# First layer opened by feature quarters: modulation chunks in column halves, X by tiles, the first projection chunk in four loads

## The chip, the cores and the metric

The kernel runs on one core of one Trainium2 chip. The metric is the device time of one execution in microseconds, the median of the runs. A core has TensorE (PE, matrix products), VectorE (DVE), ScalarE (ACT), GpSimd (POOL), and SyncE (SP), which issues most loads; 16 DMA engines move data from HBM into the on-chip memory. PE writes into eight banks.

## What is computed

A small mixed network over 256 tokens of width 1024 (and 256 context tokens): two layers of a conditioned transformer block with an expert-choice feed-forward of 16 experts, and then two layers of another kind. All weights are float32 and are read once, 639 MB in all. Only the opening of the first layer is touched by the change:

```python
silu_c, silu_cc = jax.nn.silu(c), jax.nn.silu(c_ctx)[None, :]
m_lat = jnp.split((silu_c @ mod_w[0] + mod_b[0])[:, None, :], 6, axis=-1)
m_ctx = jnp.split((silu_cc @ mod_w[0] + mod_b[0])[:, None, :], 6, axis=-1)
h_lat = rms_norm(x_lat, norm1_g[0]) * (1 + m_lat[1]) + m_lat[0]
h_ctx = rms_norm(x_ctx, norm1_g[0]) * (1 + m_ctx[1]) + m_ctx[0]
z_lat, z_ctx = h_lat @ w_in, h_ctx @ w_in        # even_mixer
```

The first product that uses tokens, `z = h @ w_in`, needs the normed X, turned so that features lie on partitions, times a column of (1 + scale) plus a column of shift per feature. Scale and shift come out of the modulation product with `mod_w`, which needs no tokens at all.

## The kernel before, in words

**Weights as a stream.** The host lays all weights out as chunks of 128 x 4096 floats (2 MB) in the order of their use. On the chip they go through a ring of six slots. SP issues one load per chunk (L961); from the second chunk of a slot on, it waits until PE has used the chunk that was there (`slot_free`, raised by PE's next product that signals nothing else). SP's queue is in order, so everything behind a waiting load waits as well. A table (`_chunks`) gives the slots: modulation chunks (mod 0, 2) go to slots 4 and 5, (mod 1, 3) to 2 and 3, projection chunks (evz 2) and (evz 3) to 0 and 1, later modulation chunks c = 4 to 11 by `MOD_SLOTS` to 4, 2, 3, 4, 2, 3, 2, 3. After the sixth of these, (mod 9), comes (evz 1).

**Modulation.** Chunk c of `mod_w[0]` holds 512 output columns for all 1024 inputs, as 8 feature blocks k. `mod_chunk` (L1160) makes for each k four products, one for each group q of 32 output rows of a bank: 32 products, each of 32 rows and 128 columns, with the conditioning vectors `sc` as the fixed operand. A product in float32 shows as two rows of the trace, so a chunk shows as x64. DVE adds the bias into `mrow` (L2492). Chunks 0 and 1 are the shift of the first norm, 2 and 3 its scale; even chunks serve features 0 to 511, odd chunks 512 to 1023. `early_cols(cc)` turns the rows of one half of the features into columns on PE, and DVE puts the norm's gain on them (L2511, L2512).

**Tokens.** ACT takes the squares of X tile by tile (4 tiles of 128 tokens), DVE scales, PE turns them into banks `n1_0` (`norm`, L1067), and `norm_split(half, ...)` multiplies by the columns (ACT even k L1978, DVE odd k L2462), and then splits each block into a high part (ACT L1931) and a low part (DVE L2468) for three-product matmuls. Weights of the projection are split in the same way, piece by piece (`z_split`; ACT L1931, DVE L2483), two pieces ahead.

**The order of the first stage** is written out by hand as slots p = 0 to 47, one projection piece (one k of one chunk) each: `z_product` of 12 matmuls of 512 columns (256 in the chunk evz 3). Tables hang other work behind a piece. Before, PE does: seven turns of each X tile, chunks (mod 0) and (mod 2) whole, columns of features 0 to 511, three filler products (`stay_busy`), then piece 0, piece 1 with (mod 1), piece 2 with (mod 3), the second columns and the eighth turn, and (mod 4, 5, ...) behind pieces 4, 6, 7, 9, 10, 11, 14, 15:

```python
MODS_FIRST, MODS_NEXT, COLUMNS_NEXT = (0, 2), {1: (0, 1), 2: (0, 3)}, 2
EV_MODS = {**MODS_NEXT, **dict(zip((4, 6, 7, 9, 10, 11, 14, 15), ((0, c) for c in range(4, 12)))), ...
```

From p = 13 on, attention runs beside the pieces: scores on PE, their maximum on DVE (L2722), exponentials on ACT (L2094), division on DVE (L2707). DVE takes the add of a modulation chunk ahead of the next scores. POOL issues two loads (attention windows and gating weights) when piece 2 has been used.

## Time and profile before

| | |
|---|---|
| median of 3 runs | 2226.4 us (2224.8 to 2227.12) |
| the profiled execution, its own time | 2228.55 us |
| its span | 2226.4 us |
| PE busy | 1974.1 us, 89% |
| DVE / ACT busy | 997.3 us, 45% / 753.9 us, 34% |
| mean granted PE clock | 0.963 of full speed |
| HBM read | 639.27 MB, 288 GB/s over the span |
| chain that ended last | PE 62%, DMA 29%, DVE 4%, ACT 3%, issue 2% |

Busy time says how much an engine worked; the chain says what the end waited for. An engine at 89% over the span can still be idle in the stretch that counts, and the share of the queues is an average of stretches in which the load sets the pace and of others where the queue waits for a free slot. Times are counted from the start of the span.

### The profile page before, as it was taken

To read this page: it belongs to the slowest core of one execution; us is meant where nothing else is said; L and a number is where in the kernel's file an instruction comes from. 1 tells how busy PE (TensorE), PEld (TensorE's weight loads), DVE (VectorE), ACT (ScalarE), POOL (GpSimd) and SP (SyncE) were. 2 spreads that over 40 slices of the span, in tenths; PEclk is the share of its full clock that TensorE was granted. 3 is DMA by queue.
4 is the path that set the end of the run, shared out by engine and by line. 5 is a ranking of instruction groups with operands and counts; after the bars stand their busy time and mean duration, and the time that the engine had idled before them with its cause. 6 is when DMAs were issued, how large, how long until landed. Compare 5 with 4: busy or idle time off the path is not lost.

```text
span 2226.4 us, 38074 instructions
## 1 busy us (share of the span) xinstructions
PE 1974.1 (89%) x16484; PEld 1473.4 (66%) x16484; DVE 997.3 (45%) x1892; ACT 753.9 (34%) x1337; POOL 26.0 (1%) x49
## 2 busy tenths in 40 slices
PE   6999999989897998866666659999999999999998
PEld 5777765444543666644444436778888888888887
DVE  3445522212221655411111105665677766567776
ACT  3344400000000655200000004655555456555544
POOL 0000100000000001100000000000000000000000
PEclk9999999999999999988887879999999999999999
DMA  9868579999999635899999997434545543356551
GB/s 390 361 233 343 219 281 427 427 427 427 427 428 424 245 133 225 327 426 427 426 426 427 426 426 292 152 123 180 217 175 189 193 172 140 126 189 222 190 192 68
DMA packets 50164, 642.76 MB, mean 289 GB/s; under 512 B 5920, under 2 KB 6192, under 8 KB 11600
## 3 DMA queue, kind: packets, MB, share of 16 engines
q1 hardware_dynamic: 45808, 620.36, 69.2%
q0 software_dynamic: 4192, 19.98, 2.4%
q8 instruction: 132, 2.16, 0.4%
q14 instruction: 32, 0.26, 0.0%
HBM read 639.27 MB, written 1.05 MB: 288 GB/s over the span
## 4 chain that ended last, share of the span: by engine, by line
PE 62%; DMA 29%; DVE 4%; ACT 3%; issue 2%; SPq 0%; DVEq 0%; ACTq 0%
PE bank L1059 59%; DMA ring<-in_stream 29%; PE bank L1067 3%; ACT ring L2094 0%; DVE weights_low L3018 0%; DVE ring L2722 0%; DVE statistics L2924 0%; ACT arena L1931 0%; ACT tokens_high_low L2289 0%; DVE arena L3119 0%; ACT weights_high L1931 0%; ACT arena L2220 0%; ACT arena L2251 0%; DVE arena L2597 0%; DVE tokens_low L2832 0%
## 5 line engine op out<-in xcount | busy, mean ns | idle before, releaser
L1059 PE MATMUL bank<-ring,arena 128*32 128x128 f32 (+4 forms) x7532 | 596.1, 379 | 198.9 <-DMA ring<-in_stream 193.2
L1059 PEld LDWEIGHTS bank<-ring,arena 128*32 128x32 f32 (+1 forms) x7532 | 358.9, 135 | 406.9 <-DMA ring<-in_stream 202.8
L3018 DVE TENSOR_TENSOR weights_low<-ring,weights_high 128x1024 fp32r<-128x1024 f32 (+2 forms) x284 | 338.2, 1193 | 243.8 <-ACT weights_high L1931 242.9
L1931 ACT ACTIVATE weights_high<-ring 128x1024 fp32r<-128x1024 f32 (+2 forms) x284 | 293.4, 1036 | 249.5 <-PE bank L1059 248.8
L1059 PE MATMUL bank<-weights_high,tokens_high_low 128*128 128x512 f32 x928 | 302.5, 397 | 0.0
L2055 ACT ACTIVATE arena<-bank 128x256 f32<-128x256 f32 (+1 forms) x64 | 21.1, 330 | 578.0 <-PE bank L1059 578.0
L2641 DVE TENSOR_TENSOR arena<-arena,bank 128x256 f32<-128x256 f32 (+1 forms) x64 | 22.7, 354 | 433.4 <-PE bank L1059 433.4
L1059 PEld LDWEIGHTS bank<-weights_high,tokens_high_low 128*128 128x128 f32 x928 | 174.2, 188 | 42.3 <-issue 6.1
L1931 ACT ACTIVATE arena<-bank 128x256 f32<-128x256 f32 (+7 forms) x217 | 86.8, 426 | 322.5 <-PE bank L1067 287.4
L2651 DVE TENSOR_TENSOR arena<-bank,arena 32x512 f32<-32x512 f32 (+1 forms) x128 | 70.9, 554 | 251.1 <-PE bank L1059 249.6
L1059 PE MATMUL bank<-weights_low,tokens_high_low 128*128 128x512 f32 x464 | 181.0, 390 | 0.0
L1059 PE MATMUL bank<-tokens_high_low,weights_high 128*128 128x512 f32 x512 | 178.7, 398 | 0.8 <-DVE weights_low L3018 0.8
L1059 PE MATMUL bank<-arena 128*128 128x128 f32 (+8 forms) x1064 | 151.9, 345 | 3.6 <-issue 2.1
L1059 PE MATMUL bank<-tokens_high_low,weights_low 128*128 128x256 f32 x512 | 133.3, 281 | 0.0
L1059 PEld LDWEIGHTS bank<-arena 128*128 128x128 f32 (+4 forms) x1064 | 100.5, 171 | 46.8 <-issue 38.7
L1059 PE MATMUL bank<-weights_high,hidden_high 128*128 128x512 f32 x320 | 124.7, 390 | 0.0
L1059 PE MATMUL bank<-weights_high,hidden_low 128*128 128x512 f32 x320 | 124.5, 389 | 0.0
L1059 PE MATMUL bank<-weights_low,hidden_high 128*128 128x512 f32 x320 | 124.5, 389 | 0.0
L1059 PEld LDWEIGHTS bank<-tokens_high_low,weights_high 128*128 128x128 f32 x512 | 93.0, 188 | 19.3 <-issue 1.4
L1067 PEld LDWEIGHTS bank<-base,arena 128*128 128x128 f32 (+1 forms) x496 | 59.9, 146 | 65.3 <-issue 50.6
L1059 PEld LDWEIGHTS bank<-tokens_high_low,weights_low 128*128 128x128 f32 x512 | 96.7, 189 | 5.7
L1067 PE MATMUL bank<-base,arena 128*128 128x128 f32 (+1 forms) x496 | 81.2, 292 | 20.6 <-DVE arena L2440 17.5
(291 smaller groups left out, 2356.9 us busy)
## 6 DMA issues: line engine op xcount, KB each, us to landing
ring<-in_stream SPq DMA_DIRECT2D x288, 2048.0 KB, 19.8
ring<-in_stream SPq DMA_DIRECT2D x24, 512.0 KB, 9.4
arena<-in_stream POOLq DMA_DIRECT2D x10, 1024.0 KB, 7.7
arena<-in_stream POOLq DMA_DIRECT2D x15, 256.0 KB, 8.8
x<-in_x_in SPq DMA_DIRECT2D x1, 2048.0 KB, 10.5
x<-in_stream POOLq DMA_DIRECT2D x1, 1024.0 KB, 17.2
arena<-in_stream POOLq DMA_DIRECT2D x2, 512.0 KB, 9.3
arena<-in_gains POOLq DMA_DIRECT2D x2, 512.0 KB, 9.1
```

The costliest lines, as they stand in the source:

```text
L1059: ins = pe.matmul(o, lhsT, rhs, start=start, stop=stop)
L1067: ins = pe.transpose(o, in_, base[0:n, IDENT:IDENT + n])
L1931: ins = act.activation(o, i, ACT.Copy)
L2055: act.activation(moe_sil[:, c, 0:width], bank(moe, (g, e, f"a{c}"))[:, 0:width], ACT.Silu)\
L2641: dve.tensor_tensor(moe_g[:, c, 0:width], moe_sil[:, c, 0:width], bank(moe, (g, e, f"b{c}"))[:, 0:width], ALU.mult)\
L2651: ins = dve.tensor_tensor(moe_yst[rows_of, s, cols], bank(moe, (g, e, "y"))[at:at + CAP, 0:yw], bc[rows_of, s if streams == 2 else 1, cols ...
L3018: dve.tensor_tensor(dst, whole, high.bitcast(F32), ALU.subtract).then_inc(sig, 1)
```

## The change

1. **Modulation in halves.** Chunks 0 to 3 are loaded as column halves (128 x 8 x 256: 1 KB runs instead of 16 KB), and `mod_half(c, h)` makes 16 products, for q = 2h and 2h + 1. Bank 7 takes all halves in turn. `early_cols(cc, h)` gives the columns of a quarter of the features (256), so it is run four times: once ahead of piece 0, and behind pieces 0, 2 and 4.
2. **X by tiles**, four loads of 512 KB; the constants `small` behind the first two halves.
3. **(evz 2) in four loads** of two feature blocks, between the halves; (evz 3) as the half of a chunk that holds data.
4. **Turns:** five of each X tile at the opening, keys 5 and 6 behind piece 1, key 7 behind piece 4. Banks 2 and 3 stay free, and piece 0 waits for its banks one by one.
5. **Weights of pieces 0 and 1 are split** ahead of, and between, the tokens' work in `norm_split`.
6. **Tables:** (mod 4 to 6) move from behind pieces 4, 6, 7 to 6, 7, 8, and (mod 7) stays behind 9; slots change.

```diff
-MODS_FIRST, MODS_NEXT, COLUMNS_NEXT = (0, 2), {1: (0, 1), 2: (0, 3)}, 2
-EV_MODS = {**MODS_NEXT, **dict(zip((4, 6, 7, 9, 10, 11, 14, 15), ((0, c) for c in range(4, 12)))),
+MODS_EARLY = ((0, 2), (1, 3))
+EARLY_AT = {0: (0, 1), 2: (1, 0), 4: (1, 1)}
+LATE_TURNS = {1: (5, 6), 4: (7,)}
+EV_MODS = {**dict(zip((6, 7, 8, 9, 10, 11, 14, 15), ((0, c) for c in range(4, 12)))),
...
-            stage("n1_0", range(KD - 1))
...
+            for k, bank in enumerate((0, 1, 4, 5, 6, 4, 5, 6)):
+                BANK_OF["n1_0", k], TURN_OF["n1_0", k] = bank, turns[bank]
+                turns[bank] += 1
+            for cc, h in ((0, 0), *EARLY_AT.values()):
+                stage("modh", [(c, h) for c in MODS_EARLY[cc]], LAST_BANK)
+                stage("modcol0", [("early", cc, h)], LAST_BANK)
...
-EARLY_SLOTS = ((4, 5), (2, 3))
-MOD_SLOTS = (4, 2, 3, 4, 2, 3, 2, 3) + (2, 3) * 6
+EARLY_SLOTS = ((4, 3), (2, 4))
+MOD_SLOTS = (3, 2, 4, 3, 2, 3, 2, 3) + (2, 3) * 6
...
-            for dst, src, name in ((sc, ccols, "c_in"), (base, base_c, "base_in"), (small, small_c, "small_in"), (X, x_in, "x_in")):
-                sp.dma_start(dst[:], src).then_inc(sem(name), 16)
+            def load_half(c, h):
+                n = CHUNK_AT["mod0", c]
+                s = slot_of(n)
+                if loads_of(n) > 1 and h == 0:
+                    sp.wait_ge(slot_free[s], freed_for(n, 0))
+                cols = slice(h * NCOL // 2, (h + 1) * NCOL // 2)
+                sp.dma_start(ring[:, s, :].rearrange("p (k n) -> p k n", k=KD)[:, :, cols],
+                             stream[n].rearrange("p (k n) -> p k n", k=KD)[:, :, cols])\
+                    .then_inc(sem(f"half_of{n}") if h else slot_loaded[s], 16)
...
+            for t in range(2 * TT):
+                load(X[:, t, :], x_in[:, t, :], f"x_in{t}")
...
-            for n in range(N_CHUNKS):
+            load_half(0, 0)
+            load_half(2, 0)
+            load(small[:], small_c, "small_in")
+            load_rows(("evz", EVZ_ORDER[0]), 0, 2)
+            load_half(0, 1)
+            load_half(2, 1)
+            for first in range(2, KD, 2):
+                load_rows(("evz", EVZ_ORDER[0]), first, first + 2)
+            for h in range(2):
+                for c in MODS_EARLY[1]:
+                    load_half(c, h)
...
+            def mod_half(c, h):
...
+                b.vacant("modh", (c, h))
+                w = chunk("mod0", c).rearrange("p (k n) -> p k n", k=KD)
+                for k in range(KD):
+                    for q in (2 * h, 2 * h + 1):
+                        mm(bank("modh", (c, h))[32 * q:32 * q + 32, 0:P], sc[:, k, :], w[:, k, q * P:(q + 1) * P], k == 0, k == KD - 1,
+                           fills("modh", (c, h)) if k == KD - 1 and q % 2 else None)
+                if h:
+                    used("mod0", c)
...
-            norm("n1_0", xn4, 4, sem("xn"), 4, range(KD - 1))
-            for c in MODS_FIRST:
-                mod_chunk(0, c)
-            b.drained("mod0", MODS_FIRST[-1])
-            early_cols(0)
-            stay_busy("mod0", MODS_NEXT[min(MODS_NEXT)][1], 3, slice(0, 512))
+            norm("n1_0", xn4, 4, sem("xn"), 4, range(5))
+            mod_half(0, 0)
+            stay_busy("modh", (2, 0), 1, slice(0, 512))
+            mod_half(2, 0)
+            early_cols(0, 0)
+            stay_busy("modh", (0, 1), 2, slice(0, 512))
...
+                if p in EARLY_AT:
+                    cc, h = EARLY_AT[p]
+                    for c in MODS_EARLY[cc]:
+                        mod_half(c, h)
+                    early_cols(cc, h)
+                if p in LATE_TURNS:
+                    norm("n1_0", xn4, 4, sem("xn"), 4, LATE_TURNS[p])
```

The order on PE from the end of X's turns to piece 0, before (silu_c is `sc`; base holds the identity; evz_high, evz_low and tokens4_high, tokens4_low are the split operands):

```order
L1059 MATMUL bank7<-ring,silu_c 32x128 [waits slot_loaded4]
L1059 MATMUL bank7<-ring,silu_c 32x128 x31
L1059 MATMUL bank7<-ring,silu_c 32x128 [waits drained7,slot_loaded5]
L1059 MATMUL bank7<-ring,silu_c 32x128 x31
L1067 MATMUL bank7<-base,arena 128x128 [waits drained7]
L1067 MATMUL bank7<-base,arena 128x128
L1059 MATMUL bank7<-base 128x512 [waits drained7]
L1059 MATMUL bank7<-base 128x512 x2
```

The same place now:

```order
L1094 MATMUL bank7<-ring,silu_c 32x128 [waits slot_loaded4]
L1094 MATMUL bank7<-ring,silu_c 32x128 x15
L1094 MATMUL bank7<-base 128x512 [waits drained7]
L1094 MATMUL bank7<-ring,silu_c 32x128 [waits drained7,slot_loaded3]
L1094 MATMUL bank7<-ring,silu_c 32x128 x15
L1102 MATMUL bank7<-base,arena 128x128 [waits drained7]
L1102 MATMUL bank7<-base,arena 128x128
L1094 MATMUL bank7<-base 128x512 [waits drained7]
L1094 MATMUL bank7<-base 128x512
L1094 MATMUL bank0<-evz_high0_60,tokens4_high_58 128x512 [waits drained0,z_tok_lo,z_w_lo]
```

Each chunk has become a half of 16 products, with one filler product between the two and two behind the turns. On PE between piece 0 and piece 1, where nothing stood before, there is now:

```order
L1094 MATMUL bank7<-ring,silu_c 32x128 [waits drained7,half_of0]
L1094 MATMUL bank7<-ring,silu_c 32x128 x15
L1094 MATMUL bank7<-ring,silu_c 32x128 [waits drained7,half_of1]
L1094 MATMUL bank7<-ring,silu_c 32x128 x15
L1102 MATMUL bank7<-base,arena 128x128 [waits drained7]
L1102 MATMUL bank7<-base,arena 128x128
L1094 MATMUL bank0<-evz_high1_62,tokens4_high_58 128x512 [waits z_tok_lo,z_w_lo]
```

The second halves of (mod 0) and (mod 2) stand there with their column turns, and `drained7` is DVE's add of the half before. SP's queue from (mod 4) on, before; the rows are (mod 4, 5, 6, 7, 8, 9), (evz 1), (mod 10):

```order
L961 DMA ring<-in_stream 128x4096 [waits slot_free4]
L961 DMA ring<-in_stream 128x4096 [waits slot_free2]
L961 DMA ring<-in_stream 128x4096 [waits slot_free3]
L961 DMA ring<-in_stream 128x4096 [waits slot_free4]
L961 DMA ring<-in_stream 128x4096 [waits slot_free2]
L961 DMA ring<-in_stream 128x4096 [waits slot_free3]
L961 DMA ring<-in_stream 128x4096 [waits slot_free0]
L961 DMA ring<-in_stream 128x4096 [waits slot_free2]
```

And now, first the four halves of (mod 1) and (mod 3) and (evz 3), then (mod 4) to (mod 9) and (evz 1):

```order
L959 DMA ring<-in_stream 128x8x256
L959 DMA ring<-in_stream 128x8x256 [waits slot_free4]
L959 DMA ring<-in_stream 128x8x256 x2
L966 DMA ring<-in_stream 128x2048
L996 DMA ring<-in_stream 128x4096 [waits slot_free3]
L996 DMA ring<-in_stream 128x4096 [waits slot_free2]
L996 DMA ring<-in_stream 128x4096 [waits slot_free4]
L996 DMA ring<-in_stream 128x4096 [waits slot_free3]
L996 DMA ring<-in_stream 128x4096 [waits slot_free2]
L996 DMA ring<-in_stream 128x4096 [waits slot_free3]
L996 DMA ring<-in_stream 128x4096 [waits slot_free0]
```

(mod 9) waits for slot 3 in both. Before, slot 3 held (mod 6); now it holds (mod 7). The first half of (mod 3) waits for slot 4, which (mod 0) leaves with its second half.

## Rows read from the trace of the kernel before

**Rows 1.** The page: span, and the queues' busy share in 40 slices.
```profile
span 2226.4 us, 38074 instructions
...
DMA  9868579999999635899999997434545543356551
```

**Rows 2.** Chain of waits, 0 to 120 us: start, length, what.
```profile
4.24 19.86 DMA ring<-in_stream
...
31.69 12.44 PE bank L1059 x164
...
46.05 29.83 PE bank L1059 x428
...
83.35 0.69 DVE ring L2722
```

**Rows 3.** Windows: stretch, length, busy of five engines, clock, DMA share, GB/s.
```profile
200.00:250.00 50.00, 49.05 (x304) 40.91 (x304) 23.35 (x50) 16.77 (x29) 1.08 (x2) 1.00 0.69 273
```

**Rows 4.** DMA issues at 2.1, 3.9, 4.2 and 128.7 us: KB, us to landing.
```profile
x<-in_x_in SPq DMA_DIRECT2D x1, 2048.0 KB, 10.5
ring<-in_stream SPq DMA_DIRECT2D x1, 2048.0 KB, 15.4
ring<-in_stream SPq DMA_DIRECT2D x1, 2048.0 KB, 19.9
ring<-in_stream SPq DMA_DIRECT2D x1, 2048.0 KB, 7.5
```

**Rows 5.** Windows again: the 1 KB runs of the conditioning vectors, and long runs.
```profile
2.00:2.30 0.30, 0.00 (x0) 0.00 (x0) 0.30 (x1) 0.00 (x0) 0.00 (x0) 1.00 0.84 280
...
15.00:20.00 5.00, 4.66 (x22) 4.69 (x23) 2.94 (x7) 3.21 (x9) 0.00 (x0) 1.00 1.01 429
```

**Rows 6.** Timeline of PE, 15 to 30 us: start, length, what, idle before.
```profile
15.34 5.79 PE L1067 MATMUL bank<-base,arena 128*128 128x128 f32 x28 [15.34 <-DVE arena L2440]
21.06 1.95 PE L1059 MATMUL bank<-ring,silu_c 128*32 128x128 f32 x64
24.15 1.96 PE L1059 MATMUL bank<-ring,silu_c 128*32 128x128 f32 x64 [1.14 <-DMA ring<-in_stream]
26.61 0.41 PE L1067 MATMUL bank<-base,arena 128*128 128x128 f32 x2 [0.51 <-DVE arena L2492]
27.43 2.84 PE L1059 MATMUL bank<-base 128*128 128x512 f32 x6 [0.41 <-DVE mod_columns L2512]
```

**Rows 7.** Timeline of PE, 899 to 902 us: turns, then the second router's logits.
```profile
899.01 1.09 PE L1067 MATMUL bank<-base,arena 128*128 128x128 f32 x8 [0.45 <-DVE arena L2440]
900.09 1.94 PE L1059 MATMUL bank<-arena,small 128*32 128x128 f32 x32
```

**Rows 8.** Timeline of DVE, 26 to 32 us.
```profile
27.14 0.17 DVE L2511 SCALAR_TENSOR_TENSOR mod_columns<-bank,small 128x8 f32<-128x8 f32 x1 [0.67 <-PE bank L1067]
...
27.41 0.99 DVE L2462 TENSOR_SCALAR arena<-bank,mod_columns 128x256 f32<-128x256 f32 x2
29.12 0.69 DVE L2468 TENSOR_TENSOR tokens_low<-arena,tokens_high 128x512 fp32r<-128x512 f32 x1 [0.72 <-ACT tokens_high L1931]
29.73 0.69 DVE L2483 TENSOR_TENSOR evz_low<-ring,evz_high 128x512 fp32r<-128x512 f32 x1
```

**Rows 9.** Timeline of PE, 60 to 96 us: (mod 7), (mod 9) and (mod 10).
```profile
68.78 1.96 PE L1059 MATMUL bank<-ring,silu_c 128*32 128x128 f32 x64
...
77.12 1.96 PE L1059 MATMUL bank<-ring,silu_c 128*32 128x128 f32 x64
...
86.27 1.96 PE L1059 MATMUL bank<-ring,silu_c 128*32 128x128 f32 x64 [1.44 <-DMA ring<-in_stream]
```

**Rows 10.** Timeline of PE, 44 to 46 us: the second columns, the eighth turn.
```profile
44.59 0.41 PE L1067 MATMUL bank<-base,arena 128*128 128x128 f32 x2 [0.51 <-DVE arena L2492]
45.42 0.63 PE L1067 MATMUL bank<-base,arena 128*128 128x128 f32 x4 [0.42 <-DVE mod_columns L2512]
```

**Rows 11.** Timeline of SP, 66 us: (mod 9) and (evz 1) are issued.
```profile
66.14 0.81 SPq L961 DMA_DIRECT2D ring<-in_stream  x2
```

**Rows 12.** Timeline of DVE, 89 us: the add of (mod 10), the next scores.
```profile
89.12 0.28 DVE L2492 TENSOR_TENSOR arena<-bank,arena 128x128 f32<-128x128 f32 x1
89.32 0.69 DVE L2722 CUSTOM_DVE_ANT_0 ring<-bank,ring 128x512 f32<-128x512 f32 x1
```

More of the change, by code:

```diff
@@ L403, in _chunks @@
         put(("evz", EVZ_ORDER[n]), EVZ_SLOTS[n])
-    mods = [(f"mod{layer}", c) for p, (layer, c) in EV_MODS.items() if p not in MODS_NEXT]
+    mods = [(f"mod{layer}", c) for p, (layer, c) in EV_MODS.items()]
     for n, key in enumerate(mods):
@@ L946, in _, with load, load_rows @@
         def _(sp):
-            for dst, src, name in ((sc, ccols, "c_in"), (base, base_c, "base_in"), (small, small_c, "small_in"), (X, x_in, "x_in")):
-                sp.dma_start(dst[:], src).then_inc(sem(name), 16)
+            def load(dst, src, name):
+                sp.dma_start(dst, src).then_inc(sem(name), 16)
+            def load_half(c, h):
[7 more added lines that the diff above has]
+                    .then_inc(sem(f"half_of{n}") if h else slot_loaded[s], 16)
+            def load_rows(key, first, last):
+                n = CHUNK_AT[key]
+                cols = slice(first * NCOL, last * NCOL)
+                sp.dma_start(ring[:, slot_of(n), cols], stream[n][:, cols])\
+                    .then_inc(sem(f"rows{first}_of{n}") if first else slot_loaded[slot_of(n)], 16)
+            load(sc[:], ccols, "c_in")
+            load(base[:], base_c, "base_in")
+            for t in range(2 * TT):
+                load(X[:, t, :], x_in[:, t, :], f"x_in{t}")
             sp.wait_ge(sem("mod_clear"), 1)
@@ L1966, in norm_out, with norm_split @@
                     ins.then_inc(frees(name, k), 1)
-            def norm_split(half, pieces):
-                first = 4 * half
+            def norm_split(cc, h, pieces=()):
                 def column(k):
                     b.filled("n1_0", k)
-                    if half:
+                    if cc:
                         act.wait_ge(sem("z_tok_lo"), k - 3)
@@ L1984, in high @@
                     copy(z_hi[:, k, :], z_tokens[:, k % 4, :], sem("z_tok_hi"))
-                b.drained("modcol0", ("early", half))
-                for n in range(2):
-                    column(first + 2 * n)
-                    high(first + n)
-                    if n < len(pieces):
-                        z_split(*Z_PIECES[pieces[n]])
-                high(first + 2)
-                high(first + 3)
+                first = 4 * cc + 2 * h
+                for n in pieces[0:1]:
+                    z_split(*Z_PIECES[n])
+                b.drained("modcol0", ("early", cc, h))
+                column(first)
+                high(first)
+                for n in pieces[1:2]:
+                    z_split(*Z_PIECES[n])
+                high(first + 1)
             def stream_split(name, s, tok, halves=range(2)):
@@ L2450, in norm_out, with norm_split @@
                     ins.then_inc(frees(name, k), 1)
[L2452 to L2454 removed]
+            def norm_split(cc, h, pieces=()):
                 def column(k):
                     b.filled("n1_0", k)
[L2458 removed]
+                    if cc:
                         dve.wait_ge(sem("z_tok_lo"), k - 3)
@@ L2469, in low @@
                         .then_inc(sem("z_tok_lo"), 1)
-                for n in range(2):
-                    column(first + 2 * n + 1)
-                    low(first + n)
-                    if n < len(pieces):
-                        z_split(*Z_PIECES[pieces[n]])
-                low(first + 2)
-                low(first + 3)
+                first = 4 * cc + 2 * h
+                for n in pieces[0:1]:
+                    z_split(*Z_PIECES[n])
+                column(first + 1)
+                low(first)
+                for n in pieces[1:2]:
+                    z_split(*Z_PIECES[n])
+                low(first + 1)
             def z_split(name, c, k):
@@ L2492, in mod_chunk, with mod_half @@
                 dve.tensor_tensor(cols, bank(name, c)[:, 0:P], cols, ALU.add).then_inc(frees(name, c), 1)
+            def mod_half(c, h):
+                b.filled("modh", (c, h))
+                rows, cols = slice(64 * h, 64 * h + 64), slice(c * P, (c + 1) * P)
+                dve.tensor_tensor(mrow[rows, cols], bank("modh", (c, h))[rows, 0:P], mrow[rows, cols], ALU.add).then_inc(frees("modh", (c, h)), 1)
             def mod_cols(layer, half):
```

84 lines of the change are left out of this document (44 added, 40 removed).

## The prediction

> **What bounds the kernel now.** I read the page first: 2226.4 us of span, and queues that are full over its first slices and again from slice 7 to 14 [rows 1]. The chain of waits comes next, because it says which of the two carries the end through the opening [rows 2]. It runs on a weight load until 24.1 us, on ACT and DVE until 31.7, and then on TensorE (PE) almost without a break until 83 us, where the softmax pieces take over. So the opening is first a matter of what has landed, then of PE's own work, and a microsecond that PE loses between 31.7 and 83 us is lost at the end. Is it also passed on? Between 200 and 250 us the queues move only 273 GB/s [rows 3]: no backlog of loads waits there, the loads wait for PE to free slots, and the later load-bound stretches start when PE gets there. I pass shifts on one to one. The profiled execution took 2228.55 us, 2.15 above the median of the three runs (2226.4); I work in differences and add them to the median.
>
> **What is brought forward.** Whole chunks land 4.85 us apart: chunk (mod 0) at 3.85 + 15.4 = 19.25, chunk (mod 2) at 4.24 + 19.9 = 24.1 [rows 4]. A half of the first one needs 2.4 us less, the small constants that now come behind it take 0.4 off, and runs of 1 KB instead of 16 KB put something on. The only 1 KB runs of the trace are the 128 of the conditioning vectors: 280 GB/s at a share of 0.84, so 333 at a full one, against 429 at 1.01 for the long ones [rows 5]. That is 0.7 us more per half if the queue's start-up is not to blame; full price on one side, nothing on the other, and I take 0.45, the side of the row. First halves then land at 16.9 and 19.8, and rows 0-1 of the projection chunk at 21.4. X by tiles ends its norms about 2.45 us after its last tile (at 12.2), before either: X is no longer a term.
>
> The Trainium skill ("DMA: Bandwidth & Descriptors", Measured) says to batch transfers to 1 MiB or more for 75% of peak, which speaks against loads of 512 KB. In this trace a queue with the next load behind it stays at 429 GB/s [rows 5], so I charge nothing for the count of loads; by the page's 341 GB/s at 1 MB the second half would land some 2.5 us later and the sum would be 2236.2.
>
> **What a half costs on PE.** This is the term that decides. A modulation chunk is 32 products of 32 output rows, four side by side per feature block, and takes 1.95 us [rows 6]. A half has 16 of them, two side by side. The trace has this very form once: the router's logits of the second layer, 16 products (x32 rows) in two groups, take 1.94 us [rows 7], as long as the 32 of a chunk. A group's next product waits for the group, not for the instruction stream. So a half costs 1.95 us, not 0.98, and the eight halves 15.6 us where four chunks cost 7.8.
>
> **Start of the first projection piece.** First half 16.9 to 18.85; 0.5 for DVE's add and the way back (26.11 to 26.61 [rows 6]); one filler product 0.95 (six rows in 2.84 [rows 6]); the second half, landed at 19.8, from 20.3 to 22.25; add and back 0.5, two turns 0.41, the two small DVE operations about 0.35 [rows 6, 8]: columns ready at 23.5. On DVE the weight's low part (0.69) now comes first, then column 1 (0.99) and the tokens' low part (0.69) [rows 8]: piece 0 starts at 25.9. Before it was 31.7 [rows 2], since it waited for four columns of which two are enough now. **Gain 5.8 us.**
>
> **From there to chunk (mod 7)**, which starts at 68.78 [rows 9]. The ten projection pieces and chunks 4 to 6 lie in this stretch in both kernels. Added:
> - second halves of chunks 0 and 2: 2 x 1.95 = 3.9 us;
> - chunks 1 and 3 as four halves: 4 x 1.95 less 2 x 1.95 = 3.9 us;
> - all halves share bank 7, so the second of each pair waits for DVE's add to the first: 3 x 0.45 = 1.35 us;
> - three sets of column turns instead of one: each a wait of 0.51 and 0.41 of turns [rows 10], 2 x 0.92 = 1.85 us;
> - eight more turns of X (keys 5 and 6) at 0.11 to 0.12 [rows 7] = 0.9, less the 0.42 wait for bank 7 ahead of key 7 that goes away [rows 10] = 0.5 us.
> **Sum 11.5 us**, and (mod 7) starts 5.7 us late. ACT and DVE hide under it: the high and low parts of a new column are ready 2.9 us after the columns, while one 2.7 us piece runs on tokens split before. The one new wait on DVE is the low part of weight piece 2, ahead of the add for (mod 0)'s second half; ACT makes its high part when rows 2-3 land at about 28.4, DVE is done at 29.8, PE asks at 30.6: covered by 0.8 us. If the loads are later it is not.
>
> **The slot table.** Chunk (mod 9) goes to slot 3 in both kernels, but the chunk used there before it was (mod 6) and is now (mod 7). Its load was issued at 66.1, right after (mod 6) [rows 11]; now it waits for (mod 7) to end at 76.45, plus 0.4, and a 2 MB load with little ahead of it lands 7.5 us after issue [rows 4]: 84.4. PE wants it at 77.12 + 5.7 = 82.8 [rows 9]. **1.6 us more**, 7.3 late in all. Behind it (evz 1) and (mod 10) follow 4.9 us apart: 94.2, where the old one was used at 86.27, 8.0 late; but DVE came to that chunk's add only at 89.1 and to the next scores at 89.3 [rows 12], half a microsecond or more after PE had them, so the chain stays 7.3 late. SP's other new wait, half 0 of (mod 3) for slot 4, ends near 31 us while loads until 34 us are still queued: nothing. The last small term, 1 MB of padding no longer loaded with (evz 3), saves 2.4 us of queue, and the 1 KB runs cost 8 x 0.45 = 3.6: the stream is 1.2 us later by (mod 4), where PE comes 8 us after the landing: nothing. POOL's two loads wait for piece 2, about when before.
>
> **Sum:** -5.8 + 11.5 + 1.6 = +7.3 us, 2226.4 + 7.3 = **2233.7 us**. A measurement of this kernel can tell about 0.2% (4.5 us) from no change; this is 0.33%.
>
> **Rivals.**
> 1. *Halves cost half* (no change). If PE's time follows the count of products, six halves after piece 0 cost 5.9 less, and the start is 1 us earlier. That is -6.8 + 5.6 on PE, and the slot wait shrinks with it. But then the stream sets the time: (mod 10) landed 1.44 us after PE asked for it [rows 9], its bytes are the same within 1 us, so it arrives with the old one or 1 us later. 2225.5 to 2227.5. Against it: [rows 7], one place only. 15%.
> 2. *Cold PE* (slower still). PE's first 28 turns take 0.207 us each, later ones 0.12 [rows 6, 7]: the lower of its two levels (1.2 and 2.4 GHz), though the granted clock column shows 1.00 there; it rises after 5.3 us of unbroken turns. Now the early work has holes between X tiles and between halves. A half at the lower level costs 1.75 us more and the filler 0.95: up to 2.7 us, 2236.4. The Trainium skill ("TensorE: Matmul & The Clock Gate", What's actually happening) has the slow state as the default and activity as what ends it; by that the risk is real, and the trace's slow turns agree. I take nothing for the sum, because turns of X start some 5 us earlier too. With the 1 KB runs at full price or worse (another 1 to 2 us on the start) 2235 to 2239. 20%.
> 3. *Faster.* X's 2 MB took 10.5 us to land [rows 4] where 5 would do at the full rate; if loads by tile lose that start-up stall, everything before piece 0 lands up to 4 us sooner. With full-price halves that gives 2229.7; below 2222 only together with rival 1 and an empty queue. 6%.
> 4. *The change does nothing that counts*, a wait I do not see absorbs it within 4 us: 7%.
>
> **Numbers.** The forecast has the remaining 52%, 2230.5 to 2236.5 by itself. The likeliest is 2233.7. The range 2227.0 to 2238.0 takes in the upper edge of rivals 1 and 4, and leaves out the rest of them and the far end of rival 2. Slower by over 0.2%: forecast and rival 2 almost whole, 0.70. Within 0.2%: rivals 1 and 4 and the forecast's lower edge, 0.25. Faster 0.05.
>
> **What would show it.** Rows bank<-ring,silu_c of x32 lasting 1.9 us (mine) or 1.0 (rival 1); piece 0 at 25.9; (mod 7) at 74.5; a DMA wait before (mod 9); turns at 0.2 us after 16 us (rival 2). I am wrong if the x32 rows are short, or if the first scores are not late while (mod 7) is.

## The result and the profile after

The change makes the kernel slower: 2237.69 us median (2236.47 to 2239.31, 4 runs) against 2226.73 (4 runs of the kernel before), a ratio of 1.0045 with an interval of 1.0033 to 1.0057. That is 11.0 us more, where the prediction said 7.3; it lies inside its range, 0.3 us from the edge.

The page of the changed kernel:

```profile
span 2237.1 us, 38109 instructions
...
PE 1983.1 (89%) x16488; PEld 1479.9 (66%) x16488; DVE 998.9 (45%) x1900; ACT 754.8 (34%) x1337; POOL 26.0 (1%) x49
...
DMA  9958579999999644899999998334545543355551
```

PE is 9.0 us busier. The chain of waits and the shares of the engines hardly move, so the page alone tells nothing of the place. The timeline of PE does; here are the rows that answer to [rows 6, 9] (start, length, what, idle before and what ended it):

```profile
11.76 3.79 PE L1102 MATMUL bank<-base,arena 128*128 128x128 f32 x14
15.49 2.82 PE L1094 MATMUL bank<-ring,silu_c 128*32 128x128 f32 x32
18.77 1.13 PE L1094 MATMUL bank<-base 128*128 128x512 f32 x2 [0.46 <-DVE arena L2555]
19.83 1.94 PE L1094 MATMUL bank<-ring,silu_c 128*32 128x128 f32 x32
22.24 0.41 PE L1102 MATMUL bank<-base,arena 128*128 128x128 f32 x2 [0.48 <-DVE arena L2555]
...
25.54 0.47 PE L1094 MATMUL bank<-evz_high,tokens_high 128*128 128x512 f32 x1 [0.51 <-issue]
...
28.45 1.94 PE L1094 MATMUL bank<-ring,silu_c 128*32 128x128 f32 x32
30.88 1.94 PE L1094 MATMUL bank<-ring,silu_c 128*32 128x128 f32 x32 [0.49 <-DVE arena L2555]
...
74.31 1.95 PE L1094 MATMUL bank<-ring,silu_c 128*32 128x128 f32 x64 [0.21 <-DMA ring<-in_stream]
80.75 1.95 PE L1094 MATMUL bank<-ring,silu_c 128*32 128x128 f32 x64 [2.86 <-DMA ring<-in_stream]
85.63 1.95 PE L1094 MATMUL bank<-ring,silu_c 128*32 128x128 f32 x64
95.40 3.28 PE L1094 MATMUL bank<-ring,silu_c 128*32 128x128 f32 x64 [2.06 <-DMA ring<-in_stream]
102.46 1.96 PE L1094 MATMUL bank<-ring,silu_c 128*32 128x128 f32 x64
129.20 1.95 PE L1094 MATMUL bank<-ring,silu_c 128*32 128x128 f32 x64
```

The x64 rows are (mod 7), (mod 8), (mod 9), (mod 10), (mod 11), and the first modulation chunk of the second layer. In the kernel before, this last one stands here:

```profile
118.39 1.95 PE L1059 MATMUL bank<-ring,silu_c 128*32 128x128 f32 x64
```

That place is called **the mark** from here on. At the mark the changed kernel is 10.81 us late, and at the end of the span 10.7 us: all of the loss is in the first 103 us. Read against [rows 2, 9]: piece 0 starts 6.15 us earlier (31.69 to 25.54), (mod 7) 5.53 late (68.78), (mod 10) 9.13 late (86.27), and the mark 10.81 late.

The x32 rows, the halves, take 1.94 us each. The wait ahead of (mod 8) was not in the forecast, and the one ahead of (mod 10) not with a slow chunk behind it. The windows show where they come from (stretch, length, busy of five engines, granted clock, DMA share, GB/s):

```profile
12.00:28.00 16.00, 14.08 (x97) 9.52 (x96) 6.67 (x15) 5.11 (x10) 0.00 (x0) 1.00 1.08 371
28.00:30.00 2.00, 2.00 (x31) 1.65 (x31) 0.00 (x0) 0.00 (x0) 0.00 (x0) 1.00 1.07 345
30.00:32.00 2.00, 1.51 (x29) 1.27 (x27) 0.29 (x1) 0.00 (x0) 0.00 (x0) 1.00 0.33 109
32.00:34.00 2.00, 1.52 (x20) 1.21 (x16) 0.52 (x3) 0.00 (x0) 0.00 (x0) 1.00 0.40 108
52.00:54.00 2.00, 1.51 (x30) 1.27 (x26) 0.29 (x1) 0.00 (x0) 0.00 (x0) 1.00 0.30 121
54.00:56.00 2.00, 1.52 (x28) 1.28 (x24) 0.29 (x1) 0.00 (x0) 0.00 (x0) 1.00 0.81 168
...
96.00:98.00 2.00, 2.00 (x44) 2.00 (x40) 1.65 (x5) 0.00 (x0) 0.00 (x0) 0.50 0.90 385
```

The queue has two holes, at 30 to 34 and 52 to 56 us, in stretches where it ran full before (422 and 415 GB/s). SP's timeline gives the reason:

```profile
31.29 0.55 SPq L959 DMA_DIRECT2D ring<-in_stream  x1
...
53.89 0.33 SPq L996 DMA_DIRECT2D ring<-in_stream  x1
...
64.59 0.33 SPq L996 DMA_DIRECT2D ring<-in_stream  x1
...
69.31 0.33 SPq L996 DMA_DIRECT2D ring<-in_stream  x1
...
76.61 1.75 SPq L996 DMA_DIRECT2D ring<-in_stream  x2
```

At 31.29 the first half of (mod 3) goes out, which waited for the second half of (mod 0) to leave slot 4. At 53.89 (mod 5) goes out, which waited for the second half of (mod 1) to leave slot 2; before, its load was issued at 39.72. (mod 7) goes out at 64.59 (before 53.88), (mod 8) at 69.31 (61.42), (mod 9) and (evz 1) at 76.61 (66.14 [rows 11]). The queue has no backlog up to there, and each load lands late by about as much as PE frees its slot late. The chain of waits of this stretch shows the two that count (start, length, what):

```profile
69.31 11.39 DMA ring<-in_stream
...
80.75 2.29 PE bank L1094 x65
83.05 12.31 DMA ring<-in_stream
```

(mod 8) can be loaded only when (mod 5) has left slot 2, and (mod 10) only when (mod 8) has left it. Behind these waits stands that of (mod 9) for (mod 7) in slot 3: its load, issued at 76.61, landed 9.0 us later, at 85.6, just as PE came to it. From 80 us on the queue is full again (410 to 442 GB/s), and (mod 10) lands in it as the second load behind (mod 9).

### The profile page after: what moved, and what is told of

It reads as the page before. It is cut to its first block, busy times and chain, and to the rows that moved or that the text cites. A ratio compares the mean times of both kernels' runs of the same rounds, so it can differ in the third digit from the quotient of the medians.

```text
span 2237.1 us, 38109 instructions
## 1 busy us (share of the span) xinstructions
PE 1983.1 (89%) x16488; PEld 1479.9 (66%) x16488; DVE 998.9 (45%) x1900; ACT 754.8 (34%) x1337; POOL 26.0 (1%) x49
## 4 chain that ended last, share of the span: by engine, by line
PE 62%; DMA 28%; DVE 4%; ACT 3%; issue 2%; SPq 0%; DVEq 0%; ACTq 0%
PE bank L1094 60%; DMA ring<-in_stream 28%; PE bank L1102 3%; DVE weights_low L3085 0%; ACT ring L2152 0%; DVE ring L2786 0%; DMA x<-in_x_in 0%; DVE statistics L2991 0%; ACT arena L1988 0%; ACT tokens_high_low L2347 0%; DVE arena L3186 0%; ACT weights_high L1988 0%; ACT arena L2278 0%; ACT arena L2309 0%; DVE arena L2660 0%
## 5 line engine op out<-in xcount | busy, mean ns | idle before, releaser
L1094 PEld LDWEIGHTS bank<-weights_low,tokens_high_low 128*128 128x128 f32 x464 | 87.3, 188 | 16.5
## 6 DMA issues: line engine op xcount, KB each, us to landing
ring<-in_stream SPq DMA_DIRECT2D x9, 1024.0 KB, 11.8
x<-in_stream POOLq DMA_DIRECT2D x1, 1024.0 KB, 17.5
```

Of the source, the lines that this page charges most:

```text
L1094: ins = pe.matmul(o, lhsT, rhs, start=start, stop=stop)
```

## The experiments

Theory T, after reading this: -6.2 us at the start, +11.7 us on PE up to (mod 7), and +5.3 us behind it from loads that wait for slots. Rival R1: the 1 KB runs make the stream late. Rival R2: PE's cost follows the count of products. Each of e1 to e12 has 5 to 12 executions, with executions of the kernel before beside them. Single executions spread more than in the first runs (those of the kernel before lie from 2224.19 to 2232.99, their medians from 2227.34 to 2227.45), so the ratio to the kernel before is the figure to compare, and the starts in the profiled execution are read beside it:

| kernel | median, us | ratio to before, interval | piece 0 | (mod 7) | (mod 10) | mark |
|---|---|---|---|---|---|---|
| before | 2226.73 | | 31.69 | 68.78 | 86.27 | 118.39 |
| after | 2237.69 | 1.0045 (1.0033 to 1.0057) | 25.54 | 74.31 | 95.40 | 129.20 |
| e1 pairs | 2231.90 | 1.0024 (1.0015 to 1.0033) | 24.50 | 68.99 | 90.02 | 122.13 |
| e2 8 KB runs | 2236.71 | 1.0047 (1.0034 to 1.0059) | 23.76 | 72.26 | 95.69 | 129.47 |
| e3 after, short loads | 2234.35 | 1.0027 (1.0018 to 1.0036) | 24.07 | 72.55 | 88.53 | 122.21 |
| e4 before, short loads | 2229.38 | 1.0009 (1.0001 to 1.0018) | 31.34 | 68.45 | 84.43 | 119.62 |
| e5 order | 2237.65 | 1.0042 (1.0029 to 1.0056) | 23.99 | 72.25 | 93.43 | 126.33 |
| e6 pairs, 8 KB, order | 2230.50 | 1.0012 (1.0003 to 1.0021) | 23.19 | 66.96 | 87.94 | 122.72 |
| e7 e6, two chunks later | 2235.23 | 1.0033 (1.0021 to 1.0046) | 22.96 | 66.78 | 102.61 | 124.22 |
| e8 before, X by tiles, half (evz 3) | 2228.59 | 1.0003 (0.9994 to 1.0012) | 30.80 | 67.97 | 84.86 | 117.61 |
| e9 order, slots | 2234.33 | 1.0033 (1.0020 to 1.0045) | 23.46 | 72.14 | 90.87 | 124.61 |
| e10 pairs, 8 KB, order, slots | 2227.97 | 1.0002 (0.9993 to 1.0011) | 24.69 | 67.18 | 85.88 | 117.99 |
| e11 e10 with 1 KB | 2233.32 | 1.0031 (1.0020 to 1.0041) | 25.67 | 72.11 | 90.49 | 122.62 |
| e12 e10 with halves | 2231.84 | 1.0019 (1.0010 to 1.0028) | 23.98 | 72.15 | 90.74 | 122.90 |

### First round: what each suspected cost is worth in the changed kernel

**e1, halves in pairs.** The shift half and the scale half of a feature quarter run as one set of products in four groups; the host swaps two bias rows so that the scale rows stand on the other partitions.

```diff
-            def mod_half(c, h):
+            def mod_pair(cc, h):
...
                 for k in range(KD):
-                    for q in (2 * h, 2 * h + 1):
-                        mm(bank("modh", (c, h))[32 * q:32 * q + 32, 0:P], ...
+                    for n, c in enumerate(MODS_EARLY[cc]):
+                        for q in (2 * h, 2 * h + 1):
+                            g = (q + 2 * n) % 4
+                            mm(bank("modh", (cc, h))[32 * g:32 * g + 32, 0:P], ...
...
```

> Halves of a scale chunk and of a shift chunk as one set of 32 products in four groups side by side (the scale rows stand on the partitions the shift does not use); one add wait instead of two; one filler ahead of the first pair. Theory T (the loss is 11.7 us of PE work in two-group halves and bank waits, against 6.2 gained at the start, plus 5.3 from loads that wait for slots which PE frees late): each pair shows as x64 in 1.95 us, piece 0 starts at about 23.7, (mod 7) at about 65 where it does not wait for its load, the queue has no hole at 31 and 53 us, and the time is 2224.5 to 2228. Rival R1 (the 1 KB runs make the stream late, and the waits ahead of (mod 8) and (mod 10) are theirs): PE is as early, but waits for loads as late as in the changed kernel, 2230 to 2232. Rival R2 (a product costs the same however it is grouped): a pair takes 3.9 us, about 2236.

The timeline of PE, the last early pair and then (mod 9) and (mod 10):

```profile
46.04 1.95 PE L1094 MATMUL bank<-ring,silu_c 128*32 128x128 f32 x64
...
79.92 1.95 PE L1094 MATMUL bank<-ring,silu_c 128*32 128x128 f32 x64 [1.18 <-DMA ring<-in_stream]
90.02 1.95 PE L1094 MATMUL bank<-ring,silu_c 128*32 128x128 f32 x64 [2.39 <-DMA ring<-in_stream]
```

A pair of 32 products takes 1.95 us, as long as a half of 16: R2 is out. Expected for (mod 7) was 65; it came at 68.99, after 1.93 us of waits for the loads of (mod 6) and (mod 7), and the time, 2231.9, is what R1 gave and not T's 2224.5 to 2228. The hole at 30 us stayed (110 GB/s from 30 to 32 us), the one at 52 us is gone. So the stream is late for more reasons than the PE work, and both theories had a part wrong.

**e2, runs of 8 KB.** The host lays chunks 0 to 3 out half by half.

```diff
-                sp.dma_start(ring[:, s, :].rearrange("p (k n) -> p k n", k=KD)[:, :, cols],
-                             stream[n].rearrange("p (k n) -> p k n", k=KD)[:, :, cols])\
+                sp.dma_start(ring[:, s, cols], stream[n][:, cols])\
...
```

> The changed kernel with chunks 0 to 3 laid out half by half by the host, so that a half is loaded in runs of 8 KB instead of 1 KB; nothing else. T: the first halves land up to 1 us earlier and piece 0 starts up to 0.7 earlier; the two holes of the queue are set by slots that PE frees and stay, so (mod 8) and (mod 10) still wait 2 us or more each: 2236.3 to 2237.7. R1: the queue is 3 us ahead from there on, the waits shrink, 2232 to 2234.5.

The windows of e2:

```profile
12.00:28.00 16.00, 14.08 (x119) 9.74 (x120) 6.10 (x14) 4.50 (x10) 0.00 (x0) 1.00 1.01 412
28.00:30.00 2.00, 1.51 (x29) 1.27 (x27) 0.29 (x1) 0.00 (x0) 0.00 (x0) 1.00 0.16 61
48.00:50.00 2.00, 2.00 (x20) 1.47 (x21) 0.02 (x1) 0.00 (x0) 0.00 (x0) 1.00 0.34 139
50.00:52.00 2.00, 1.51 (x30) 1.27 (x26) 0.29 (x1) 0.00 (x0) 0.00 (x0) 1.00 0.01 2
```

The queue moves 412 GB/s where it moved 371, and the holes open 2 to 4 us earlier and end at the same slots: the gain of the runs turns into idle queue. R1 is refuted for this kernel, and T's 2236.3 to 2237.7 holds. Not all of T does: piece 0 came 1.8 us earlier and not up to 0.7, and (mod 8) waits 1.40 us and not 2, while (mod 9) now waits 2.26 and (mod 10) 3.58.

**e3 and e4, short loads.** Both kernels load only a quarter of (mod 4) to (mod 11), and leave in the rest of the slot what was there.

```diff
-                    sp.dma_start(ring[:, s, :], stream[n]).then_inc(slot_loaded[s], 16)
+                    cols = slice(0, CHUNK // 4 if n in [CHUNK_AT["mod0", c] for c in range(4, 12)] else CHUNK)
+                    sp.dma_start(ring[:, s, cols], stream[n][:, cols]).then_inc(slot_loaded[s], 16)
```

> The changed kernel, but of modulation chunks 4 to 11 of the first layer only the first quarter is loaded; the rest of the slot holds the chunk before. T: no wait of PE for a load between 70 and 100 us, no fall of the granted clock at 96 us, and the shift of (mod 7) against the kernel before, 5.5 us, is what is left at the end of the opening: 2237.7 - 5.3 = 2232.4, between 2231.3 and 2233.5. If the waits only cover a later wait for the other engines: above 2235.

> The same cut in the kernel before. Its (mod 10) waited 1.44 us for its load, of which DVE covers about 0.5: T expects 2225.3 to 2226.5, so that e3 less e4 is 5.5 to 7.5 us, the price of the PE work less the earlier start, without the stream. If the stream carries the whole difference, e3 less e4 is under 2 us.

In e3 the mark comes 7.0 us earlier than in the changed kernel, of which 1.5 lies ahead of piece 0 (below): 5.5 us for the stream, T's 5.3. The ratio gives less, 1.0027 against 1.0045, 4.0 us, and the median of 2234.35 lies 0.9 above the expected range. The 5.5 and T's 5.3 both include the 1.6 us that (mod 10) lost at the lower clock. (mod 7) is 4.1 us later in e3 than in e4.

e4 did not do as expected (2229.38, where at most 2226.5 was expected): (mod 10) runs 1.84 us earlier than before, and yet the mark is 1.2 us later. The timeline of PE in e4 shows why:

```profile
94.08 0.70 PE L1060 MATMUL bank<-ring 64*128 64x256 f32 x4 [2.25 <-ACT ring L1932]
...
97.09 0.63 PE L1060 MATMUL bank<-evz_high,tokens_high 128*128 128x512 f32 x1
```

ACT's exponentials end when they end: PE gets to the same scores at 94.08 (94.42 before), having waited 2.25 us for ACT instead of 0.76. Behind that wait the matmuls of 512 columns take 0.63 us instead of 0.39, and the granted clock between 95 and 100 us is 0.66. So an earlier (mod 10) was worth 0.3 us and cost 1.6. The same happens between 150 and 160 us (0.83). In the kernel before, neither stretch is below 1.00. The difference e3 less e4 (2.6 us at the mark, 4.0 by the ratios) therefore does not isolate the PE work as I had meant it to; 5.5 to 7.5 had been expected.

### Second round: free the slots in time

**e5, order.**

```diff
-EARLY_AT = {0: (0, 1), 2: (1, 0), 4: (1, 1)}
-LATE_TURNS = {1: (5, 6), 4: (7,)}
-EV_MODS = {**dict(zip((6, 7, 8, 9, 10, 11, 14, 15), ((0, c) for c in range(4, 12)))),
+EARLY_AT = {0: (0, 1), 2: (1, 0), 3: (1, 1)}
+LATE_TURNS = {1: (5, 6), 3: (7,)}
+EV_MODS = {**dict(zip((4, 6, 7, 9, 10, 11, 14, 15), ((0, c) for c in range(4, 12)))),
...
-            for h in range(2):
-                for c in MODS_EARLY[1]:
-                    load_half(c, h)
+            load_half(1, 0)
+            load_half(1, 1)
             load_rows(("evz", EVZ_ORDER[1]), 0, KD * z_width("evz", EVZ_ORDER[1]) // NCOL)
+            load_half(3, 0)
+            load_half(3, 1)
```

> The changed kernel with its halves as they are, but slots freed in time: the load order is both halves of (mod 1), (evz 3), both halves of (mod 3), so that 2 MB more lie in the queue while (mod 3) waits for slot 4; the halves (1,1) run behind piece 3, and (mod 4 to 6) behind pieces 4, 6, 7 as in the kernel before. T (stream term = slots freed late): no hole of the queue at 31 and 53 us, no wait ahead of (mod 8), (mod 10) later by no more than PE's own lateness, 2231 to 2233.5, so 4 to 6 us better than the changed kernel with the same PE work. If the stream was late because of the 1 KB runs: within 1.5 us of the changed kernel.

A miss in the time: 2237.65, which is where the rival, the 1 KB runs, had put it; e2 and the rows below speak for another cause. The hole at 30 to 34 us is gone, the one at 52 to 56 has shrunk to a dip at 48 to 52 (share 0.86, 271 GB/s), and there is no wait ahead of (mod 8). But the wait has moved one chunk on. PE's timeline at (mod 9), and the window ahead of that load:

```profile
83.51 2.62 PE L1095 MATMUL bank<-ring,silu_c 128*32 128x128 f32 x64 [2.84 <-DMA ring<-in_stream]
```

```profile
72.00:74.00 2.00, 2.00 (x67) 1.81 (x66) 1.31 (x3) 0.42 (x1) 0.00 (x0) 1.00 0.11 41
```

The queue is empty at 72 to 74 us: (mod 9) waits for (mod 7) to leave slot 3. That is the slot term of the prediction, which the other waits had covered in the changed kernel. The mark is 2.9 us earlier there; behind it, at 160 to 163 us, PE again waits 2.28 us for ACT and runs at the lower clock for some 3 us, which costs 1.6. That the median does not move at all is not fully accounted for by this.

**e6, e5 with pairs and 8 KB runs**, and **e7**, which also takes (mod 10) and (mod 11) behind pieces 16 and 17:

```diff
-EV_MODS = {**dict(zip((4, 6, 7, 9, 10, 11, 14, 15), ...
+EV_MODS = {**dict(zip((4, 6, 7, 9, 10, 11, 16, 17), ...
-MODS_SAVED = 16
+MODS_SAVED = 18
```

> e5 with the pairs of e1 and the 8 KB runs of e2. T: the PE work of pairs leaves piece 0 near 23.5 and every piece 3 us or more earlier than in the kernel before; what sets the time is then the stream alone, full from 8 us to (mod 10), which carries 1 MB less (2.4 us) than before: (mod 10) lands at 83.5 to 85.5 instead of 86.2, and the time is 2224 to 2226.5. If ACT and DVE bound the stretch behind it, 2226 to 2227.5, no change against the kernel before.

> e6 with (mod 10) and (mod 11) behind pieces 16 and 17 instead of 14 and 15, and what follows from their rows behind piece 18. T: PE no longer waits for (mod 10) at piece 14, and goes on with pieces for which (evz 1) has landed 4.9 us earlier: 2221 to 2225. If the softmax chain on ACT and DVE sets the stretch from 85 us on: as e6 within 1 us.

e6 missed its 2224 to 2226.5, for the same reason as e5. Its timeline of PE at (mod 9):

```profile
78.16 3.62 PE L1094 MATMUL bank<-ring,silu_c 128*32 128x128 f32 x64 [2.78 <-DMA ring<-in_stream]
```

2.78 us of wait and then 1.67 us because the chunk takes 3.62 instead of 1.95; the granted clock in these 2 us is 0.56.

e7 is 4.7 us worse than e6 by the medians. Its 2235.23 lies outside both of its expected ranges. The row of its first piece of 512 columns behind the scores says what took over:

```profile
95.40 0.76 PE L1094 MATMUL bank<-evz_high,tokens_high 128*128 128x512 f32 x1 [3.42 <-DVE arena L2764]
```

PE came there earlier and waited for DVE; the two chunks that had filled the time had been moved away. At the mark e7 is only 1.5 us behind e6; where the rest is lost was not looked for.

**e8, two parts of the change alone**, in the kernel before.

```diff
-            for dst, src, name in (..., (small, small_c, "small_in"), (X, x_in, "x_in")):
+            for dst, src, name in (..., (small, small_c, "small_in"), *((X[:, t, :], x_in[:, t, :], f"x_in{t}") for t in range(2 * TT))):
...
-                    sp.dma_start(ring[:, s, :], stream[n]).then_inc(slot_loaded[s], 16)
+                    cols = slice(0, KD * 256 if n == CHUNK_AT["evz", 3] else CHUNK)
+                    sp.dma_start(ring[:, s, cols], stream[n][:, cols]).then_inc(slot_loaded[s], 16)
```

> The kernel before with two parts of the change alone: X in four loads by tiles, and (evz 3) loaded as the half that holds data. T: X is no bound, nothing from it; 1 MB less ahead of (mod 10) takes its 1.44 us wait away, of which DVE covered some 0.5: 2225 to 2226.7, the same as before within 0.1%. If X by tiles cuts the start-up of the queue, piece 0 is 1 us or more earlier.

No change that can be measured (a ratio of 1.0003), as expected, though the median of 2228.59 lies above the expected 2226.7. The opening did change: (mod 0), issued at 5.27 us, landed 12.0 us later at 17.3, against 19.25 in the kernel before. With X in four loads the stream behind it is 1.9 us earlier; between the kernel before and e4, which are the same up to there, it differs by 0.4. Piece 0 came 0.9 us earlier and the mark 0.8. Its PE timeline holds something else:

```profile
17.32 1.95 PE L1060 MATMUL bank<-ring,silu_c 128*32 128x128 f32 x64 [1.59 <-DMA ring<-in_stream]
22.22 2.49 PE L1060 MATMUL bank<-ring,silu_c 128*32 128x128 f32 x64 [2.94 <-DMA ring<-in_stream]
...
26.26 4.83 PE L1060 MATMUL bank<-base 128*128 128x512 f32 x6 [0.40 <-DVE mod_columns L2513]
```

The turns are done before (mod 0) lands, PE waits 1.59 and 2.94 us, and behind that runs at the lower of its levels: the same six filler rows took 2.84 us [rows 6].

### Third round: the slot table, and each cost alone on e10

**e9, e5 with one more edit**, and **e10, e6 with it**:

```diff
-MOD_SLOTS = (3, 2, 4, 3, 2, 3, 2, 3) + (2, 3) * 6
+MOD_SLOTS = (3, 2, 3, 4, 2, 3, 2, 3) + (2, 3) * 6
```

> e5 with one number of the slot table moved: (mod 4 to 11) go to slots 3, 2, 3, 4, 2, 3, 2, 3, so that (mod 9) follows (mod 6) in slot 3 as in the kernel before, and not (mod 7). T (what was left of the stream's lateness in e5 is the wait for (mod 7)): the 2.84 us ahead of (mod 9), the 0.7 us at the lower clock behind it and the 0.69 ahead of (mod 10) go, (mod 10) starts about 4 us earlier than the 93.43 of e5, and the first chunk of the second layer, at 126.33 in e5, at 122 to 123.5; time 2232 to 2235. If another wait takes the place: as e5 within 1.5 us.

> e6 (pairs, 8 KB runs, new load order) with the slot table of e9. T: no wait ahead of (mod 9), which costs 2.78 us and 1.66 at the lower clock in e6; (mod 10) starts at 83.5 to 85 instead of 87.94, before the 86.27 of the kernel before. What follows is bound by the softmax chain on ACT and DVE, so little of it reaches the first chunk of the second layer: there 117 to 119.5 (118.39 in the kernel before, 122.72 in e6), and the time is 2225 to 2228, within 0.1% of the kernel before. Only if that chain starts earlier as a whole: under 2224.

The PE timeline of e10, its first pair, (mod 9), (mod 10) and the mark:

```profile
17.58 2.92 PE L1094 MATMUL bank<-ring,silu_c 128*32 128x128 f32 x64
...
76.00 1.95 PE L1094 MATMUL bank<-ring,silu_c 128*32 128x128 f32 x64
85.88 1.95 PE L1094 MATMUL bank<-ring,silu_c 128*32 128x128 f32 x64 [2.17 <-DMA ring<-in_stream]
...
117.99 1.95 PE L1094 MATMUL bank<-ring,silu_c 128*32 128x128 f32 x64
```

The wait ahead of (mod 9) is gone in both. e10 takes back all of the loss, 2227.97 and a ratio of 1.0002: no difference from the kernel before. (mod 10) missed its 83.5 to 85 by 0.9 us. The kernel does not win either, though PE asks for (mod 10) at 83.7, 1.1 us before the kernel before did (84.83): the load lands at 85.88, and the queue carried 416 GB/s from 12 to 28 us and 426 from 78 to 84. What is left is the stream, and it is not free of holes: from 44 to 50 us the queue moves 227 GB/s in e10 and 425 in the kernel before. By these rows that is 1.2 MB, or 2.8 us of queue (an estimate), a little more than the 2.4 us that the megabyte no longer loaded gives back; it was not pursued.

e9 has the time that I expected, 2234.33, but its mark (124.61) is 1.1 us later than the latest that I had given; (mod 10) takes 3.14 us at the lower clock behind a wait of 2.36, so the 0.7 us of low clock that I had wanted gone came back larger.

**e11 and e12** put one cost back into e10: the 1 KB runs, and the halves in two groups. They use the edits of e1, e2 and the changed kernel over again.

> e10 with the 1 KB runs of the changed kernel: the price of these runs where no slot is freed late. From 12 to 30 us the queue moved some 360 GB/s with them (e1) and 415 with 8 KB runs (e2, e6), 1.2 MB less, so the stream is 3 us later: (mod 10) starts 1.5 to 3 us later than in e10 and the time is 1 to 3 us above it. If the runs cost nothing once the slots are free in time: within 0.7 us of e10 at (mod 10).

> e10 with the halves of the changed kernel (16 products in two groups, one chunk after the other) in the place of the pairs; equally e9 with 8 KB runs. It prices the two-group halves where neither slots nor short runs make the stream late. T: from piece 0 to (mod 9) PE needs 57.3 us as in e9 (23.46 to 80.80) and not 51.3 as in e10 (24.69 to 76.00), and no wait covers the difference: (mod 10) starts at 87.5 to 90.5 instead of 85.88, the first chunk of the second layer at 120.5 to 123 instead of 117.99, and the time is 2.5 to 5 us above e10's. If the stream sets the time whatever PE does, within 1 us of e10.

The PE timeline of e11, its first and third pair:

```profile
17.95 3.56 PE L1095 MATMUL bank<-ring,silu_c 128*32 128x128 f32 x64 [2.10 <-DMA ring<-in_stream]
...
41.44 3.18 PE L1095 MATMUL bank<-ring,silu_c 128*32 128x128 f32 x64 [3.32 <-issue]
```

and its windows:

```profile
12.00:28.00 16.00, 12.06 (x95) 8.15 (x94) 6.09 (x14) 4.72 (x10) 0.00 (x0) 0.89 1.08 368
42.00:44.00 2.00, 2.00 (x48) 2.00 (x43) 0.00 (x0) 0.00 (x0) 0.00 (x0) 0.50 1.03 407
```

The same edit that was worth nothing in the changed kernel (e2) costs 4.6 us at (mod 10) and at the mark here, and 0.29% of the time by the ratios (1.0031 against 1.0002). I expected 1 to 3. In e11 two pairs ran at the lower clock (3.56 and 3.18 instead of 1.95), 2.8 us in all, behind waits of 2.10 and 3.32; in e10 the first pair took 2.92, 1.0 us. So 1.8 of the 4.6 are the clock. The load behind the second of these waits was issued at 31.67 and landed after 9.7 us, in e10 at 30.67 and after 6.8. The profiled execution of e11 is the fastest of its nine.

The halves in e12 cost 4.9 us at (mod 10) and at the mark, 0.17% by the ratios, inside the 2.5 to 5 expected ((mod 10) came 0.2 us after the latest expected); PE needs 57.0 us from piece 0 to (mod 9) (23.98 to 80.97) against 51.3 in e10. But the premise, that no slot makes the stream late here, does not hold. The windows of e12:

```profile
46.00:48.00 2.00, 2.00 (x31) 1.65 (x31) 1.70 (x3) 0.81 (x2) 0.00 (x0) 1.00 0.03 12
48.00:50.00 2.00, 1.51 (x29) 1.27 (x27) 0.29 (x1) 0.00 (x0) 0.00 (x0) 1.00 0.00 0
```

The queue stands empty for 4 us, and from 54 to 58 us it moves 215 GB/s: the halves free slots late here too. At (mod 10) PE comes 5.0 us later than in e10 and its load lands 4.9 us later, so the 4.9 us are the price of the halves with the slots that they hold back, and no run here parts the two. The two prices do not add: both together (e9) are 6.6 us at the mark, and with the halves in place the 1 KB runs cost 0.1 us at (mod 10) and 1.7 at the mark (e9 less e12).

## Why the prediction was right, and where it was not

- **In short.** The mechanism was right in kind: PE's halves at full price, and behind them loads that wait for a slot. Which slots, and how much, was not: that term had 1.6 us and 5.3 were lost, and the forecast came out 3.7 us low (7.3 against 11.0). The time lies in the range by 0.3 us only, and the start came right by errors that cancel; that much is luck.
- **What a half costs on PE: right.** 1.94 us in every one of the eight rows of the changed kernel but the first; from piece 0 to (mod 7) PE needs 48.56 us, the 0.21 of waiting left out, and needed 37.09 before. That is 11.47 more; the sum said 11.5. Rival 1 fails by the x32 rows, and e1 shows that it is the grouping that counts: 32 products in four groups cost as much as 16 in two.
- **Passing a shift on one to one: right here.** 10.81 us at the mark became 10.7 at the end of the span. In e1 to e12 the two differ by up to 2.4 us, in either direction (e11: 4.2 and 1.8; e5: 7.9 and 10.3).
- **Start of the first piece: right in the number, by two errors that cancel.** Predicted 25.9, measured 25.54. The halves landed at 14.6 and 17.5 us (issued at 5.00 and 5.70, 9.6 and 11.8 us to landing), 2.3 us before my 16.9 and 19.8. Rival 3's stall, which the sum had at nothing, can account for most of it: with X in four loads, the stream of e8 is 1.9 us earlier. Against that, the turns of X took 0.27 us each instead of 0.12 and held PE until 15.49, 0.9 us after the half had landed, so X was still a term; and the first half took 2.82 us instead of 1.94: rival 2, cold PE, came true in part. The clock column shows 1.00 there, as it did in the kernel before. In e3, e5 and e9, whose code up to piece 0 is the changed kernel's, the first half took 1.94 and piece 0 came at 24.07, 23.99 and 23.46. The Trainium skill ("TensorE: Matmul & The Clock Gate", What's actually happening) has the slow state as the default; the first rows of this trace agree, and how far into the opening it lasts differs from one profiled execution to the next.
- **The slot table: the step that failed.** I gave it 1.6 us, for (mod 9) alone; from (mod 7) to the mark 5.3 were lost, 3.6 of them waits for late loads and 1.6 the clock behind the last wait. The sentence on SP's other new wait, "ends near 31 us while loads until 34 us are still queued: nothing", was wrong by its second half: the wait ended at 31.29 as said, but the queue was running dry from 30 us on (a share of 0.33 from 30 to 32). I left out that (mod 5) now waits for the second half of (mod 1), 14.2 us later than before, and that (mod 7) and (mod 8) wait for chunks used 8 to 11 us later. (mod 8) cost 2.86 us; (mod 9) then had landed in time, since PE was late itself, and its own wait shows only where the others are removed (e5, e6). e3, which loads only a quarter of these chunks, has none of the waits, and its mark is 5.5 us earlier beyond its earlier start. (mod 10) landed at 95.40, 1.2 after the predicted 94.2. I had discounted 0.7 us of its lateness because DVE came to that add late; it did not apply, DVE waited for PE by then. The clock, lower for 3.3 us after a wait of 2.06, added 1.6. In sum -6.15 (start) + 11.47 (PE up to (mod 7)) + 0.21, 2.92 and 0.68 (what is lost at (mod 7), at (mod 8) and up to (mod 10)) + 1.63 (up to (mod 11), the clock) = +10.8 at (mod 11), and 10.8 at the mark.
- **Stream otherwise: half right.** The 1 KB runs: I charged 3.6 us to the queue and nothing to the end. The rate says 371 GB/s against 412, and in the changed kernel nothing at the end (e2). But this held only because later slots hid it; in e10 they cost 4.6, 1.8 of them the clock. The Trainium skill ("DMA: Bandwidth & Descriptors", Measured), which the prediction weighed, goes by the size of a transfer and gives 341 GB/s at 1 MB, for loads issued from GpSimd. With the 1 MB loads in 8 KB runs, and 512 KB loads beside them, the queue moved 412 to 417 GB/s here, and with the 2 MB loads of the kernel before 427 in the same stretch (12 to 28 us). So the count of loads costs little, and the length of the runs more.
- **Rivals 3 and 4:** X by tiles brought the stream forward by 1.9 us (e8), of the up to 4 that rival 3 had, and nothing of it can be measured in the time. No hidden wait absorbed the loss (rival 4).

## What to carry to other kernels

In a ring of slots such as this one, how late a load comes is set by when its slot is freed. If a chunk is used later than before, follow every load that waits for that slot, and the next one, and not only the one whose table entry changed. Count matmul groups, not matmuls, when a product is cut in half: outputs of 32 rows should be paired so that they fill the four groups of a bank (e1). And price an edit on a kernel in which nothing else hides it; the 1 KB runs cost 0 or 4.6 us according to what stood next in line. And look at the queue of that kernel too: e10 still has a dip, and e12 a hole of 4 us.
